# A layer's opening reordered: tokens loaded first, shift and scale weights in four groups of two channel blocks, three feature tiles accumulated meanwhile

## What was changed

The token tiles 3 and 4 load ahead of the weights. Each `ad` set now holds the shift and the scale of the same two channel blocks, so that a pair of blocks can be modulated after every set. The position rows stay in PSUM: VectorE adds them from there (`xp`), GpSimd adds only the column part. A third tile, k0, accumulates with q0 and q1 (`fk`). VectorE modulates seven of the eight blocks (`mdl`), ScalarE one. The tables for the later stages (FROWS, WS) load after the weights and are transposed at the end of the opening (`consts` 1).

```diff
@@ -58,14 +58,20 @@
 
 
 
-HEAD_STEPS = [("pos", 0), ("xs", 0), ("xs", 1), ("xt", 0), ("xs", 2), ("xt", 1), ("xs", 3), ("ad", 0), ("xs", 4),
-              ("xt", 2), ("consts", 0), ("xt", 3), ("rows", 0), ("xt", 4), ("ad", 2), ("rows", 2), ("mod", 0), ("first", 0),
-              ("ad", 1), ("first", 1), ("rows", 1), ("ad", 3), ("first", 2), ("rows", 3), ("first", 3), ("mod", 1),
-              ("first", 4), ("first", 5), ("first", 6), ("first", 7)]
+HEAD_STEPS = [("pos", 0), ("xp", 1), ("xs", 0), ("xp", 2), ("xs", 1), ("xt", 0), ("xp", 3), ("xs", 2), ("xt", 1), ("xp", 4),
+              ("xs", 3), ("xt", 2), ("xs", 4), ("consts", 0), ("xt", 3), ("xt", 4), ("ad", 0), ("split", 1), ("rows", 0),
+              ("mdl", 0), ("mod", 0), ("split", 2), ("mod", 1), ("first", 0), ("first", 1),
+              ("ad", 1), ("rows", 1), ("mdl", 1), ("mod", 2), ("split", 3), ("mod", 3), ("fk", 0), ("first", 2), ("fk", 1),
+              ("first", 3), ("ad", 2), ("fk", 2), ("rows", 2), ("mdl", 2), ("mod", 4), ("mod", 5), ("fk", 3), ("first", 4),
+              ("first", 5), ("ad", 3), ("fk", 4), ("rows", 3), ("mdl", 3), ("mod", 6), ("mod", 7), ("fk", 5), ("first", 6),
+              ("first", 7), ("fk", 6), ("fk", 7), ("consts", 1)]
+XT_SHARED = (3, 4)
+ACT_MOD = (1,)
+DVE_MOD = (0, 2, 3, 4, 5, 6, 7)
 HEAD_UNITS = 16
-STEP_PAIR = {("ad", 0): 0, ("rows", 0): 1, ("ad", 2): 0, ("rows", 2): 1, ("ad", 1): 2, ("rows", 1): 3, ("ad", 3): 2,
-             ("rows", 3): 3, ("consts", 0): 3, ("xt", 0): 2, ("xt", 1): 3, ("xt", 2): 2, ("xt", 3): 2, ("xt", 4): 3,
-             ("mx", 0): 2, ("mx", 1): 3, ("ct", 0): 2}
+STEP_PAIR = {("ad", 0): 3, ("rows", 0): 3, ("ad", 2): 3, ("rows", 2): 3, ("ad", 1): 3, ("rows", 1): 3, ("ad", 3): 3,
+             ("rows", 3): 3, ("consts", 0): 3, ("consts", 1): 3, ("xt", 0): 2, ("xt", 1): 0, ("xt", 2): 2, ("xt", 3): 1,
+             ("xt", 4): 0, ("k", 0): 2, ("mx", 0): 2, ("mx", 1): 3, ("ct", 0): 2}
...
-AD_BLOCKS = [range(4 * i, 4 * i + 4) for i in range(4)] + [range(24 + 2 * i, 26 + 2 * i) for i in range(8)]
+AD_BLOCKS = [[2 * i, 2 * i + 1, KC + 2 * i, KC + 2 * i + 1] for i in range(4)] + [range(24 + 2 * i, 26 + 2 * i) for i in range(8)]
...
@@ -358,8 +365,9 @@
         HKEPT, _ = at("HKEPT", [P, 10, D], F32R, h_at)
         HALL, _ = at("HALL", [P, 10, D], F32, h_at)
         WLOA, _ = at("WLOA", [P, RING, SLOT], F32, wlo_at)
-        AREA = ([WLOA[:, i, :] for i in (0, 1)] + [HALL[:, i, :] for i in (0, 1, 2, 5, 6, 7)]
-                + [WLOA[:, i, :] for i in (2, 3)] + [HALL[:, i, :] for i in (3, 4, 8, 9)] + [GATE[:, i, :] for i in (0, 1)])
+        POSU, _ = at("POSU", [P, 2, D], F32, base["QK"] + 2048)
+        AREA = ([WLOA[:, i, :] for i in range(4)] + [HALL[:, i, :] for i in (2, 7, 3, 8, 4, 9)]
+                + [POSU[:, i, :] for i in range(2)] + [GATE[:, i, :] for i in range(2)] + [XSA[:, i, :] for i in range(2)])
...
@@ -607,7 +615,7 @@
                 n += 1
             goal[at_] = n
         for at_ in range(len(HEAD_STEPS)):
-            goal[at_] = HEAD_UNITS + 1 if at_ >= HEAD_STEPS.index(("ad", 2)) else 0
+            goal[at_] = max([0] + [HEAD_UNITS + m for kind, m in HEAD_STEPS[:at_ + 1] if kind == "split"])
         goal[PLAN.index(("C", 8))] = goal[PLAN.index(("C", 9))] = UPTO[("C", 9)] + 1
         goal[PLAN.index(("gf", 0))] = UPTO[("gf", 0)] + RING
...
@@ -674,6 +682,10 @@
                 if u[0] in ("ada", "ga"):
                     _, p, q = u
                     return [(0, 2, 512, ada_v[:, 2 * q:2 * q + 2, 512 * p:512 * p + 512])]
+                if u[0] == "ad" and u[1] < 4:
+
+                    b, c = AD_BLOCKS[u[1]][2 * (u[2] // 2)], 4 * (u[2] % 2)
+                    return [(0, 4, 2 * P, ada_v[:, c:c + 4, P * b:P * (b + 2)])]
                 if u[0] == "ad":
                     b, n = AD_BLOCKS[u[1]][0], len(AD_BLOCKS[u[1]])
...
@@ -744,19 +756,20 @@
 
             for h in range(2):
                 sp.dma_start(POSC[64 * h:64 * h + 64, :], pos_col).then_inc(pos_in, 16)
+            for g in (3, 4):
+                load_x(g)
             for n in range(2):
                 load(n)
-            load_x(3)
-            for n in (2, 3):
-                load(n)
-            load_x(4)
             for dst, src in consts:
                 sp.dma_start(dst, src).then_inc(consts_in, 16)
-            for n in (4, 5, HEAD_UNITS, 6, 7, HEAD_UNITS + 1):
+            for n in (2, 3, HEAD_UNITS, HEAD_UNITS + 1, 4, 5, 6, 7, HEAD_UNITS + 2, 8, 9, 10, 11, 12, 13):
                 load(n)
-            for n in range(8, HEAD_UNITS):
+            sp.wait_ge(x_normed, 2)
+            for n in (14, 15):
                 load(n)
-            for n in range(HEAD_UNITS + 2, UP0):
+            for dst, src in tables:
+                sp.dma_start(dst, src).then_inc(tables_in, 16)
+            for n in range(HEAD_UNITS + 3, UP0):
                 load(n)
                 if HEAD_UNITS + 4 <= n < HEAD_UNITS + 4 + len(later):
...
@@ -811,10 +824,8 @@
                 pool.wait_ge(x_in[g], 16)
                 if g == 1:
                     pool.wait_ge(pos_in, 16 * 2)
-                    pool.wait_ge(pos_made, 2)
                 x = XS[g]
-                pool.tensor_tensor(x[:, 0:512], x[:, 0:512], POSR[:, g - 1, :], ALU.add)
-                pool.tensor_tensor(x[:, 512:D], x[:, 512:D], POSC[:, :], ALU.add).then_inc(x_pos, 1)
+                pool.tensor_tensor(x[:, 512:D], x[:, 512:D], POSC[:, :], ALU.add).then_inc(x_col, 1)
 
             make(pool.memset(MASK[:, :, :], 0.0))
...
@@ -970,39 +984,30 @@
                 scaled_copy(Y[:, k, 0:CTX], Y[:, k, 0:CTX], 0, 0, k)
                 scaled_copy(Y[:, k, CTX:TOK], Y[:, k, CTX:TOK], 0, 1, k).then_inc(h_act, 1)
 
-            def modulated_half(half):
-
-                act.wait_ge(mod1, half + 1)
-                for g in range(TILES - 2, TILES):
-                    wait_copied(act, ("xt", g))
-                modulate(4 * half)
-                for k in range(4 * half, 4 * half + 4):
-                    if k % 2:
-                        act.wait_ge(h_dve, k // 2 + 1)
-                    else:
-                        act.wait_ge(h_act, k // 2 + 1)
-                    act.activation(Hhi[:, k, :], Y[:, k, :], ACT.Copy).then_inc(h_hi, 1)
-                    if k == 0:
-                        split_to(HEAD_UNITS + 2)
-                    if k % 4 == 0:
-                        modulate(k + 2)
+            def modulated(k):
+
+                act.wait_ge(mod1, k // 2 + 1)
+                if k == 0:
+                    for g in range(TILES):
+                        wait_copied(act, ("xt", g))
+                if k in ACT_MOD:
+                    modulate(k)
+                    act.wait_ge(h_act, ACT_MOD.index(k) + 1)
+                else:
+                    act.wait_ge(h_dve, DVE_MOD.index(k) + 1)
+                act.activation(Hhi[:, k, :], Y[:, k, :], ACT.Copy).then_inc(h_hi, 1)
 
             def mix(s):
                 kind, n = s
                 if kind == "mod":
-                    modulated_half(n)
-                elif kind == "pos":
-                    act.wait_ge(pos_full, 1)
-                    for i in range(2):
-                        act.activation(POSR[:, 2 * i:2 * i + 2, :], PAIR[2 + i][:, :].rearrange("p (g n) -> p g n", g=2),
-                                       ACT.Copy).then_inc(pos_made, 1)
+                    modulated(n)
                 elif kind == "xs":
 
                     if n == 0:
                         act.wait_ge(x_in[0], 16)
-                        act.wait_ge(pool_made, 10)
                     else:
                         act.wait_ge(x_pos, n)
+                        act.wait_ge(x_col, n)
                     act.activation(JUNK[:, :], XS[n], ACT.Square, accum_out=STAT[:, 0, 0, n:n + 1])\
                         .then_inc(x_sq, 1)
...
@@ -1237,13 +1243,20 @@
 
                 t = wait_filled(dve, s)
                 b, n = AD_BLOCKS[s[1]][0], len(AD_BLOCKS[s[1]])
+                if s[1] < 4:
+
+                    for m in range(2):
+                        c = KC * m + b
+                        last = dve.tensor_tensor(MODC[:, c:c + 2, :], t[:, 4 * m:4 * m + 4].rearrange("p (m g) -> p m g", g=2),
+                                                 BCOL[:, c:c + 2].unsqueeze(2).to_broadcast([P, 2, 2]), ALU.add)
+                    last.then_inc(drained[USE[s][0]], 1)
+                    wait_copied(dve, s)
+                    modulation(0, b, b + 2)
+                    return
                 dve.tensor_tensor(MODC[:, b:b + n, :], t[:, 0:2 * n].rearrange("p (m g) -> p m g", g=2),
                                   BCOL[:, b:b + n].unsqueeze(2).to_broadcast([P, n, 2]), ALU.add)\
                     .then_inc(drained[USE[s][0]], 1)
-                if s[1] in (2, 3):
-                    wait_copied(dve, s)
-                    modulation(0, 4 * (s[1] - 2), 4 * (s[1] - 1))
-                elif b + n == 5 * KC:
+                if b + n == 5 * KC:
```

(115 more changed lines are left out.)

## What the kernel has to compute

```python
...
def trunk_layer(x, cond, st, norm_g, ada_w, ada_b, w_in, ...):
    mod = (jax.nn.silu(cond) @ ada_w + ada_b).astype(x.dtype).reshape(cond.shape[0], N_MOD, 1, D_MODEL)
    sh1, sc1, gt1, sh2, sc2, gt2 = [mod[:, i] for i in range(N_MOD)]
    h = rms_norm(x, norm_g[0]) * (1 + sc1) + sh1
    y, st = mixer_sublayer(h, st, w_in, ...)        # begins with z = h @ w_in
...
    xs = x_sample + grid_sincos(T, D_MODEL).astype(x_sample.dtype)[None]
```

## The kernel as it stood

| what | before |
|---|---|
| device time, median of three (lowest to highest) | 790.48 us (789.98 to 790.88) |
| span of the profiled execution | 788.3 us |
| TensorE matmul busy | 753.1 us, 96% |
| VectorE busy | 465.2 us, 59% |
| ScalarE busy | 309.3 us, 39% |
| TensorE share of the chain that ended last | 87% |
| TensorE busy, 30 to 35 us and 35 to 40 us | 1.05 and 4.28 of 5 us |
| granted clock, 30 to 35 us and 35 to 40 us | 0.89 and 0.50 of full speed |

### Its profile

One profiled execution on the slowest core, in us unless ns is written; L12 is line 12 of the kernel. 1 busy time (PEld: TensorE's weight loads), 2 busy tenths in 40 slices (PEclk: granted clock), 3 DMA queues, 4 the chain that ended last, 5 costly groups with the idle time before them and its releaser, 6 DMA issues.

```text
span 788.3 us, 12561 instructions
## 1 busy us (share of the span) xinstructions
PE 753.1 (96%) x4754; PEld 680.5 (86%) x4754; DVE 465.2 (59%) x739; ACT 309.3 (39%) x514; POOL 79.1 (10%) x123
## 2 busy tenths in 40 slices
PE   3699999999998999899999999999999999999996
PEld 2479899989886878899999999999999978878784
DVE  2542275786866479665555655565555667556754
ACT  5633412212232267643534344343352423426442
POOL 6700004222202511000000000000000000000000
PEclk9899999999999999999999999999999999999999
DMA  9954206784568653232221221312222146533561
GB/s 290 357 134 137 75 28 180 224 164 139 174 218 280 182 154 88 65 97 81 80 80 53 80 80 57 102 53 80 80 80 80 54 134 196 203 109 120 206 233 56
DMA packets 98669, 104.07 MB, mean 132 GB/s; under 512 B 6903, under 2 KB 79767, under 8 KB 98503
## 3 DMA queue, kind: packets, MB, share of 16 engines
q1 hardware_dynamic: 93143, 91.64, 37.6%
q0 software_dynamic: 3632, 10.20, 4.7%
q10 hardware_dynamic: 1856, 1.71, 0.8%
HBM read 100.75 MB, written 2.80 MB: 131 GB/s over the span
## 4 chain that ended last, share of the span: by engine, by line
PE 87%; ACT 4%; DVE 4%; DMA 2%; issue 2%; SPq 1%; POOL 0%; DVEq 0%; ACTq 0%
PE PAIR L1775 51%; PE PAIR L1966 22%; PE PAIR L1785 4%; PE PAIR L1722 2%; PE PAIR L1764 2%; DMA XS<-in_x_sample_dram 2%; PE PAIR L1920 1%; ACT WHI L961 1%; PE PAIR L1731 1%; PE PAIR L1739 1%; DVE T L1617 1%; PE PAIR L1900 1%; PE PAIR L1917 1%; DVE X L1625 1%; PE PAIR L1929 1%
## 5 line engine op out<-in xcount | busy, mean ns | idle before, releaser
L1775 PE MATMUL PAIR<-Hhi,WHI 128*128 128x320 f32 x928 | 217.3, 311 | 2.1 <-DVE Hlo L1658 1.1
L1775 PE MATMUL PAIR<-Hlo,WHI 128*128 128x320 f32 x928 | 215.4, 309 | 0.0
L1775 PE MATMUL PAIR<-Hhi,WLO 128*128 128x320 f32 x928 | 215.2, 309 | 0.0
L1775 PEld LDWEIGHTS PAIR<-Hhi,WHI 128*128 128x128 f32 x928 | 155.8, 188 | 4.4 <-issue 2.5
L1775 PEld LDWEIGHTS PAIR<-Hhi,WLO 128*128 128x128 f32 x928 | 156.2, 188 | 0.0
L1775 PEld LDWEIGHTS PAIR<-Hlo,WHI 128*128 128x128 f32 x928 | 156.1, 188 | 0.0
L1222 DVE TENSOR_TENSOR WLO<-RAW,WHI 128x1024 fp32r<-128x1024 f32 (+1 forms) x68 | 82.9, 1226 | 45.9 <-ACT WHI L961 42.6
L1172 ACT ACTIVATE UP<-PAIR 128x128 f32<-128x128 f32 x132 | 36.5, 350 | 133.9 <-PE PAIR L1775 133.9
L1683 DVE SCALAR_TENSOR_TENSOR CV<-UP,FW,CV 128x642 f32<-128x642 f32 x88 | 78.2, 888 | 12.0 <-DVE CV L1679 1.5
L1679 DVE TENSOR_SCALAR CV<-UP,FW 128x642 f32<-128x642 f32 x44 | 24.4, 556 | 84.4 <-ACT UP L1172 83.4
L961 ACT ACTIVATE WHI<-RAW 128x1024 fp32r<-128x1024 f32 (+1 forms) x68 | 70.7, 1048 | 6.3 <-DMA RAW<-in_w_out_dram 4.6
(11 more groups left out here) (254 smaller groups left out, 884.1 us busy)
## 6 DMA issues: line engine op xcount, KB each, us to landing
RAW<-in_ffn_up_dram SPq DMA_DIRECT2D x44, 512.0 KB, 3.7
RAW<-in_ffn_down_dram SPq DMA_DIRECT2D x44, 512.0 KB, 4.0
RAW<-in_w_in_dram SPq DMA_DIRECT2D x20, 512.0 KB, 7.8
RAW<-in_ada_w_dram SPq DMA_DIRECT2D x20, 512.0 KB, 4.8
WLOA<-in_ada_w_dram SPq DMA_DIRECT2D x16, 512.0 KB, 6.3
HALL<-in_ada_w_dram SPq DMA_DIRECT2D x10, 512.0 KB, 10.0
RAW<-in_w_out_dram SPq DMA_DIRECT2D x10, 512.0 KB, 6.6
out_dram<-X SPq DMA_DIRECT2D x5, 512.0 KB, 5.5
```

What stands on the lines that cost most here:

```text
L1775: last = pe.matmul(t[:, 512 * half:512 * half + HALF], w[:, n_or_slot, cols(k)], h[:, k, HALF * half:HALF * half + HALF], start=(k == 0 an ...
```

## Measured

New time over old: 1.0217, so slower.

| | before | after |
|---|---|---|
| device time, median of four (lowest to highest) | 790.23 us (789.25 to 790.88) | 806.98 us (806.75 to 808.91) |
| ratio of after to before, 95% interval | | 1.0217 (1.0204 to 1.0229) |
| span of the profiled execution | 788.3 us | 807.1 us |
| first accumulation starts | 35.72 us | 32.88 us |
| q0, q1, k0 and k1 complete | 74.16 us | 91.72 us |

The change made the kernel 2.2% slower, 16.75 us by the medians. The profiled execution is the slowest of its four (808.91 us), so its trace shows about 2 us more than that.

A forecast was written before the change was run, and what follows sets the result against it. The order of work on TensorE, not the transfers, was taken to set the time. An earlier start (-4), added work (+3.4) and longer waits (+8) summed to +7.4 us: 798.0 us, range 790.5 to 804.0.

The forecast's parts named there:

- The start: Opening: tokens land earlier and the first accumulation no longer waits for a second set and its columns, so 4 us earlier.
- The added work: Behind the first accumulation: one more set and its columns, 2.65 us, and about 0.7 for the tables' transposes; 3.4 in all.
- The waits: TensorE idle behind the chain after three sets, not one, and before the columns: 9.6 us in place of 1.4, 8 more.
- The way to the other side: Opening: tokens and first set through by 27 us, gaps about 1 us each, kernel 786 us; faster by over 0.2%: 0.18.
- The transfers: Opening: the prediction said transfers do not set the time; a later rival said narrower set weights do, reordering no better than 800.
- the third tile: Opening, later rival: k0's weight division and the stretched opening cost time; without it 796 to 798 us.

## Afterwards

### Why the prediction was wrong

The forecast was 798.0 us, slower by 7.5; the kernel took 806.98, slower by 16.75. The direction was right, and so was the mechanism that it named, waits of TensorE behind the chain of every set; what it left out was the lower clock behind such waits.

**The main cause.** After the change TensorE, which goes through its list in order, waits for every pair of channel blocks behind one chain (shift and scale columns, modulation, high part, low part), with at most one block of the third tile k0 to do meanwhile: 12.0 us of waits behind the first accumulation, 1.5 before. Behind most of these waits its granted clock was also at 0.50 (1.2 GHz) in place of 1.00 (2.4 GHz). With the same loads and the same work, but each set of shifts and scales computed one group ahead of its use and the divisions of the weights into high and low parts early, the kernel took 792.6 us in place of 806.98: 14.4 of the 16.75 us are a matter of the order of the steps.

The account of the opening, up to the end of the fourth feature tile k1 (74.16 us before, 91.72 after), from the profiled executions:

| term | forecast | by the traces |
|---|---|---|
| first accumulation starts earlier | -4 | -2.8 (35.72 to 32.88) |
| one more set (1.86), its columns (0.87), the tables' transposes (0.91) behind it | +3.4 | +3.6 |
| waits of TensorE behind it | +8 | +10.5 (1.5 to 12.0) |
| matmuls at the lower clock | not in the sum | +5.5 (2.4 to 7.9) |
| sum | +7.4 | +16.8, of 17.6 measured |

The lower clock's term is what the accumulations after a wait took above the same number of matmuls at full clock in the kernels with other orders or filled waits: 6.26 and 5.32 us against 3.71, 7.58 against 5.51, and k1's 8.72 against 7.04; before, 3.57 against 1.86 and a set at 2.57 against 1.86. The remaining 0.8 us is not attributed, nor are the 1.2 us by which the two spans differ behind k1.

**The start, forecast 4 us earlier.** It came 2.8 us earlier in the profiled execution. The tokens were there earlier, but the first set then took 3.62 us on TensorE, at a granted clock of 0.50, against 1.86 for the later ones. With only the two weight divisions moved, which changes nothing up to there, the first set took 1.91 us in its profiled execution and the accumulation started at 30.83 us, 4.9 earlier than before. So what this term lacked was the clock too.

**The added work, forecast 3.4 us.** One more set with its columns, 2.65 us, and 0.7 us for the transposes of tables that now stand here: measured 2.73 and 0.91. The size was right.

**The waits, forecast at 9.6 us in place of 1.4.** The ones that were named came as described: 4.54 us after the second set, because k0's weights are divided behind the modulation (4.5 forecast), 2.13 after the third and fourth (2.2 forecast), 0.86 before the columns (0.7 forecast). Missed was a fifth: k1's weights are divided on VectorE behind the copies of the tables, so that k1 waits 2.33 us. With the divisions of k0's and k1's weights moved early, and nothing else, the kernel took 803.19 us.

**The clock, left out of the sum.** This is the step that failed. The profile before showed it: 0.50 from 35 to 40 us, after TensorE had been busy for 1.05 of 5 us. The forecast took every accumulation behind a wait at full speed. The trace of after shows 0.50 behind four of the waits of 2.1 to 4.5 us; behind one of 2.13 us it stayed at 1.00. With the four waits before an accumulation of a pair filled by 70 matmuls that nobody reads, the clock stayed at 1.00 behind them, the kernel took 801.52 us, and the 144 accumulations of the opening 33.7 us in place of 40.6. The wait before k1 was left unfilled there, and behind it the clock fell to 0.50 as in after. The Trainium skill, page "TensorE: Matmul & The Clock Gate", section "Loop structure matters more than you think", says: "Whether your matmuls stay warm is determined by your loop nest". The trace agrees: with the order of steps alone changed, the clock was 1.00 in every stretch of 8 us from 40 to 88 us (in the fastest of four executions), where it had been between 0.75 and 1.00.

**The way to the other side, 786 us with small gaps because VectorE runs ahead.** It did not come. VectorE could not run ahead, since its next input, the next set's row, comes from TensorE, and TensorE came to that set only behind the accumulations. Where the set was put ahead, the gaps did close.

**The transfers and the third tile were not the cause.** From 24 us to the end of k1 no wait of TensorE's matmuls was ended by a transfer, and in the stretch from 64 to 72 us nothing was moved any more. With the weight divisions early, the kernel took 810.06 us without the third tile (k0's blocks taken out of the opening) and 803.19 us with it, so k0's blocks are useful filling.

**What stays open.** Reordered, the kernel was still at 1.0031 of before (1.0009 to 1.0054), with runs from 790.12 to 794.39 us. In its profiled execution k1 was complete 1.7 us earlier than before (72.42 against 74.16 us), and the span was the same, 788.3 us; in later stages that was lost. That execution was the fastest of the four. The two at about 794 us had a mean granted clock of 0.985 and 0.987, the two at 790 and 791 us one of 0.994 and 0.993; where the slower ones lost it is not shown, and the cause stays open.

### What to carry to other kernels

Dividing a serial preparation into smaller groups brings the latency of the whole chain anew with every group, unless the engine that does the main work starts the next group's preparation before it uses the present one. Here even that only came back to the time of before (1.0031 of it) and gained nothing. Count for each wait both its length and what the work behind it costs at the lower clock: here 10.5 and 5.5 us. When an additional task is meant to fill waits, look whether its own inputs are prepared in the very queue that is the bottleneck: k0's weights stood behind the modulation, and so the filling came late itself.

### What the runs showed of the hardware

Added matmuls that nobody reads can make a kernel faster: 70 of them (11.1 us of busy time, placed in the waits) took 5.5 us off the time. The Trainium skill, page "TensorE: Matmul & The Clock Gate", section "Why this matters for your kernels", advises against idle gaps between bursts of matmuls for the sake of the clock; the runs agree: behind the filled waits the clock stayed at 1.00, and behind the one left open it fell to 0.50.

The lower clock does not follow every wait of one and the same length. In one execution of the kernel after, two waits of 2.13 us ended at 61.98 and at 74.22 us. The clock about 1 us behind each (us, busy time of each engine; then the granted clock, DMA share, GB/s):

```profile
63.00:64.00 1.00, 1.00 (x5) 1.00 (x5) 0.00 (x0) 0.00 (x0) 0.00 (x0) 0.50 0.00 0
...
75.00:76.00 1.00, 1.00 (x9) 1.00 (x8) 0.00 (x0) 0.00 (x0) 0.00 (x0) 1.00 0.00 0
```

So the time of such an opening is uneven: the order with early weight divisions had the clock fall before the last pair and needed 8.26 us for what had taken 5.54, but computed the first set in 1.91 us where it had taken 3.62.
